# Where the input is normed, and which engine copies the wide chunks out of PSUM, in a one-layer hybrid attention and state-space step

**Trace summary.** One profiled execution on the slowest core, in us unless ns is written; L12 is line 12 of the kernel. 1 busy time (PEld: TensorE's weight loads), 2 busy tenths in 40 slices (PEclk: granted clock), 3 DMA queues, 4 the chain that ended last, 5 costly groups with the idle time before them and its releaser, 6 DMA issues.

```text
span 796.7 us, 15515 instructions; the slowest of 8 cores (789.6 to 796.7 us)
## 1 busy us (share of the span) xinstructions
PE 765.6 (96%) x6457; PEld 742.6 (93%) x6457; DVE 415.9 (52%) x892; ACT 324.0 (41%) x541; POOL 142.7 (18%) x80
## 2 busy tenths in 40 slices
PE   2898999999999999999999999999999999999996
PEld 2787999999999999999999999999989999999995
DVE  3566878668778778768675211333431355111102
ACT  4665476557554666547665212434211321000100
POOL 1421121121112112111004335344000012000001
PEclk9998999999999999999999999999999999999998
DMA  8812344244243233132345225995587695888870
GB/s 211 273 60 69 104 135 132 80 133 135 80 133 128 71 99 101 55 97 64 100 131 157 80 80 174 300 273 174 159 279 249 204 314 161 280 284 281 290 242 29
DMA packets 46421, 127.47 MB, mean 160 GB/s; under 512 B 4736, under 2 KB 17824, under 8 KB 46240
## 3 DMA queue, kind: packets, MB, share of 16 engines
q1 hardware_dynamic: 45872, 125.32, 50.6%
q10 hardware_dynamic: 480, 1.16, 0.4%
HBM read 122.02 MB, written 11.16 MB: 167 GB/s over the span
## 4 chain that ended last, share of the span: by engine, by line
PE 91%; DVE 3%; DMA 2%; issue 1%; POOL 1%; ACT 0%; SPq 0%; POOLq 0%
PE ps L858 32%; PE ps L862 15%; PE ps L864 14%; PE ps L863 14%; PE ps L904 4%; PE ps L869 2%; DMA xloc<-x_loc_dram 2%; PE ps L922 1%; PE ps L918 1%; DVE cacc L1451 1%; PE ps L905 1%; PE ps L1007 1%; PE ps L743 1%; PE ps L815 1%; PE ps L986 1%
## 5 line engine op out<-in xcount | busy, mean ns | idle before, releaser
L862 PE MATMUL ps<-hH,wH 128*128 128x344 f32 (+3 forms) x648 | 209.3, 323 | 0.0
L864 PE MATMUL ps<-hH,wL 128*128 128x344 f32 (+3 forms) x648 | 203.8, 315 | 0.0
L863 PE MATMUL ps<-hL,wH 128*128 128x344 f32 (+3 forms) x648 | 203.7, 314 | 0.0
L526 POOL TENSOR_TENSOR wL<-wraw,wH 128x1024 fp32r<-128x1024 f32 x47 | 116.3, 2476 | 301.4 <-ACT wH L520 301.1
L862 PEld LDWEIGHTS ps<-hH,wH 128*128 128x128 f32 x648 | 122.2, 189 | 2.9 <-issue 0.4
L864 PEld LDWEIGHTS ps<-hH,wL 128*128 128x128 f32 x648 | 122.2, 189 | 0.0
L863 PEld LDWEIGHTS ps<-hL,wH 128*128 128x128 f32 x648 | 122.1, 189 | 0.0
L1451 DVE SCALAR_TENSOR_TENSOR cacc<-craw,par,cacc 128x1035 f32<-128x1035 f32 (+1 forms) x72 | 113.5, 1576 | 5.7 <-ACT cacc L1206 3.9
L858 PE MATMUL ps<-mixs,wraw 128*128 128x136 f32 x784 | 91.4, 279 | 0.0
L858 PEld LDWEIGHTS ps<-mixs,wraw 128*128 128x128 f32 x784 | 91.1, 190 | 0.1
L858 PE MATMUL ps<-ownh,wraw 128*128 128x136 f32 x704 | 90.9, 284 | 0.0
(11 more groups left out here) (297 smaller groups left out, 1065.0 us busy)
## 6 DMA issues: line engine op xcount, KB each, us to landing
wraw<-w_stream_dram SPq DMA_DIRECT2D x186, 512.0 KB, 4.8
dr<-cum_scr SPq DMA_DIRECT2D x16, 328.0 KB, 3.6
xloc<-x_loc_dram SPq DMA_DIRECT2D x2, 1376.0 KB, 17.0
vraw<-cache_dram SPq DMA_DIRECT2D x9, 256.0 KB, 10.4
kt<-keys_dram SPq DMA_DIRECT2D x4, 512.0 KB, 6.8
kvs_out<-cache_dram SPq DMA_DIRECT2D x2, 992.0 KB, 7.3
xloc<-x_loc_dram SPq DMA_DIRECT2D x2, 688.0 KB, 12.1
sT<-state_ssm_dram SPq DMA_DIRECT2D x16, 64.0 KB, 3.5
```

Of the source, the lines that this page charges most:

```text
L526: eng.tensor_tensor(wL[u % RAW][:, :], wraw[u % RAW][:, :], wH[i % SPL][:, :].bitcast(F32), ALU.subtract).then_inc(w_lo if i else w_lo0, 1)
L862: pe.matmul(bank(q), wh, sH[:, k, lo:hi], start=k == 0, stop=False)
L863: pe.matmul(bank(q), wh, sL[:, k, lo:hi], start=False, stop=False)
L864: mm = pe.matmul(bank(q), wl, sH[:, k, lo:hi], start=False, stop=end)
```

**Starting point.**

| what | value |
|---|---|
| time before, median of 2 (lowest, highest) | 803.7 us (797.56, 809.83) |
| profiled execution, time | 798.49 us |
| its span, slowest core (fastest core) | 796.7 us (789.6 us) |
| busy: TensorE, VectorE, ScalarE, GpSimd | 765.6, 415.9, 324.0, 142.7 us |
| TensorE before its first product | 15.07 us |
| longest waits of TensorE: first low part of the input, squares by GpSimd, `te`, `de` | 15.1, 3.6, 2.1, 1.3 us |
| VectorE's multiplying copies into the convolution rows (68) | 34.0 us, mean 501 ns |
| ScalarE's high parts of weights (48), GpSimd's low parts (47) | 49.8, 116.3 us |

**Task.**

```python
def rmsnorm(x, w):
    xf = x.astype(jnp.float32)
    y = xf * lax.rsqrt(jnp.mean(xf * xf, axis=-1, keepdims=True) + RMS_EPS)
    return (y * w.astype(jnp.float32)).astype(x.dtype)

def layer(x, kv_past, conv_prev, ssm_prev, p):
    h = rmsnorm(x, p['pre_mix_norm'])
    u = h @ p['w_in']
    qkv, z, xbc, dt_raw, gate_raw = split_in(u)
    ...
    conv_in = jnp.concatenate([conv_prev.astype(x.dtype), xbc], axis=1)
    conv = p['conv_b']
    for i in range(CONV_W):
        conv = conv + conv_in[:, i:i + l] * p['conv_w'][i]
    conv = jax.nn.silu(conv)
    ...
    dt = jax.nn.softplus(dt_raw.astype(jnp.float32) + p['dt_bias'].astype(jnp.float32))
    ...
```

**Patch.** The input is multiplied in place by `rs` and the norm weight before it is split; the sums of squares are made per piece with all 128 columns of `ones`, the dt product is made from the split normed input in three chunks, and ScalarE copies the chunks of the kinds B, C, x, k0 and k12. VectorE copies the others, now without a factor.

```diff
+ON_DVE = "zgqbaouvd"
+TAKEN = []
+_n = {"act": 0, "dve": 0}
+for _c in CHUNKS:
+    _e = "dve" if _c[0] in ON_DVE else "act"
+    _n[_e] += 1
+    TAKEN.append((_e, _n[_e]))
...
-TAKES[0], TAKES[1], TAKES[2] = [], [], [0, 1, 2]
...
-_at(3, "dt1")
-_at(4, "dt1v", 0)
-_at(4, "dt1v", 1)
-_at(5, "dt1v", 2)
...
-_at(chunk_of("C", 1) + 3, "dt2")
+_at(chunk_of("B", 0), "dt1")
...
+_at(chunk_of("C", 1) + 1, "dt2")
...
-STEPS = []
+STEPS = [("sum", 0), ("sum", 1), ("sum", 2), ("dtc", 0), ("sum", 3)]
 for _q in range(NC):
-    if _q == 2:
-        STEPS.append(("sum",))
+    if 1 <= _q < 3:
+        STEPS.append(("dtc", _q))
...
 GpSimd
+            def low_hidden(c):
+
+                for i, s in enumerate((slice(KD // 2, H_POOL), slice(0, KD // 2))):
+                    pool.wait_ge(hH_done, 2 * c + i + 1)
+                    pool.tensor_tensor(hL[:, s, normed(c)], xloc[:, s, normed(c)], hH[:, s, normed(c)].bitcast(F32),
+                                       ALU.subtract).then_inc(hL_pool, 1)
...
 TensorE
-                            mm = pe.matmul(X[0][32 * g:32 * g + 32, dst], ones[:, 0:32], sq[k // 4][:, k % 4, cols], start=k == 0, stop=k == KD - 1)
...
-                            mm = pe.matmul(X[4][32 * g:32 * g + 32, dst], wdtn[:, k * SH:(k + 1) * SH], xloc[:, k, cols], start=k == 0, stop=k == KD - 1)
+            def step_sum(c):
...
+                        mm = pe.matmul(X[c][:, 0:width(c)], ones, sq[half][:, k, 0:width(c)], start=half == 0 and k == 0,
+                                       stop=half == 1 and k == KD // 2 - 1)
...
+            def step_dtc(c):
...
+                    pe.matmul(dst, wh, hH[:, k, cols], start=k == order[0], stop=False)
+                    pe.matmul(dst, wh, hL[:, k, cols], start=False, stop=False)
+                    mm = pe.matmul(dst, wl, hH[:, k, cols], start=False, stop=k == order[-1])
...
 ScalarE
+                act.wait_ge(mm_done, q + 1)
+                if kind in "CBx":
...
+                    ins = act.copy(row[:, CW - 1 + lo:CW - 1 + last], b[:, 0:last - lo])
...
 VectorE
-                        dve.scalar_tensor_tensor(out=hL[:, k, piece(c)], in0=xloc[:, k, piece(c)], scalar=norms[:, k:k + 1],
-                                                 in1=hH[:, k, piece(c)].bitcast(F32), op0=ALU.mult, op1=ALU.subtract).then_inc(hL_done, 1)
...
+                for c in range(len(NORM)):
+                    cols = normed(c)
+                    dve.wait_ge(rs_sqrt, c + 1)
+                    dve.reciprocal(rs[:, cols], rs[:, cols]).then_inc(rs_done, 1)
+                    dve.wait_ge(rs_done, c + 1)
+                    for k in [*range(KD // 2, KD), *range(KD // 2)]:
+                        dve.scalar_tensor_tensor(out=xloc[:, k, cols], in0=xloc[:, k, cols], scalar=norms[:, k:k + 1], in1=rs[:, cols],
+                                                 op0=ALU.mult, op1=ALU.mult).then_inc(xn_done, 1)
+
+                    dve.wait_ge(hH_done, 2 * c + 1)
+                    dve.tensor_tensor(hL[:, last, cols], xloc[:, last, cols], hH[:, last, cols].bitcast(F32), ALU.subtract).then_inc(hL_dve, 1)
...
-                ins = dve.tensor_tensor(row[:, CW - 1 + lo:CW - 1 + last], b[:, 0:last - lo], rs[:, lo:last], ALU.mult)
```

More of the change, by code:

```diff
@@ L550, in token_tile, with columns, normed, width @@
             return a[:, i * P:(i + 1) * P] if i < NT else a[:, DEC:DEC + DS]
[L552 to L557, removed]
+        def columns(c):
+            return slice(c * CH, (c + 1) * CH)
+        def normed(c):
+            return slice(*NORM[c])
+        def width(c):
+            return NORM[c][1] - NORM[c][0]
         def rows(a, n):
@@ L575, in load_unit @@
                 sp.dma_start(wraw[u % RAW][:, :], t["w_stream"][u]).then_inc(raw_in[u % RAW], 16)
+            sp.dma_start(ones, t["consts"][:, P:2 * P]).then_inc(ones_in, 16)
             sp.dma_start(par[:, :], t["par"]).then_inc(par_in, 16)
-            for c in range(len(PIECES)):
-                sp.dma_start(xloc[:, :, piece(c)], t["x_loc"][:, :, piece(c)]).then_inc(x_in[c], 16)
-                if c == 0:
+            for c in range(len(NORM)):
+                sp.dma_start(xloc[:, :, normed(c)], t["x_loc"][:, :, normed(c)]).then_inc(x_in[c], 16)
+                if c == 1:
+                    sp.dma_start(wdt[:, :], t["w_dt"]).then_inc(wdt_in, 16)
+                elif c == 2:
                     load_unit(0)
[L582 to L585, removed]
             sp.dma_start(consts[:, 0:P], t["consts"][:, 0:P]).then_inc(const_in, 16)
             sp.dma_start(consts[:, 2 * P:], t["consts"][:, 2 * P:]).then_inc(const_in, 16)
-            for u in range(2, RAW):
+            for u in range(1, RAW):
+                if u == RAW - 1:
+                    sp.wait_ge(ss_mm, 2 * len(NORM))
                 load_unit(u)
@@ L669, in _ @@
         def _(pool):
[L670 to L673, removed]
-            pool.wait_ge(wdt_in, 16)
-            pool.wait_ge(par_in, 16)
-            pool.tensor_tensor(wdtn[:, :].rearrange("p (k h) -> p k h", k=KD), wdt[:, :].rearrange("p (k h) -> p k h", k=KD),
-                               norms[:, 0:KD].unsqueeze(2).to_broadcast([P, KD, SH]), ALU.mult).then_inc(wdtn_done, 1)
+            def low_hidden(c):
[3 more added lines that the diff above has]
+                                       ALU.subtract).then_inc(hL_pool, 1)
+            pool.memset(craw[0][:, :], 0.0).then_inc(pads, 1)
+            pool.memset(craw[1][:, :], 0.0).then_inc(pads, 1)
+            pool.wait_ge(wdt_in, 16)
+            pool.tensor_copy(wdtH[:, :], wdt[:, :]).then_inc(wdt_hi, 1)
+            pool.wait_ge(wdt_hi, 1)
+            pool.tensor_tensor(wdtL[:, :], wdt[:, :], wdtH[:, :].bitcast(F32), ALU.subtract).then_inc(wdt_split, 1)
+            low_hidden(0)
+            low_hidden(1)
+            low_part(pool, SPLIT_UNITS[0])
+            low_hidden(2)
+            low_hidden(3)
             for i in range(1, SPL - 1):
                 low_part(pool, SPLIT_UNITS[i])
+            pool.wait_ge(xn_done, KD * len(NORM))
+            pool.tensor_copy(ownh[:, :, 0:P], xloc[:, :, OWN0:SEQ:RES])
+            pool.tensor_copy(ownh[:, :, P:NO], xloc[:, :, SEQ:LT]).then_inc(ownh_done, 1)
             def step_chunk(q):
@@ L746, in step_rsb @@
[L746 to L761, removed]
-                            mm = pe.matmul(X[4][32 * g:32 * g + 32, dst], wdtn[:, k * SH:(k + 1) * SH], xloc[:, k, cols], start=k == 0, stop=k == KD - 1)
+            def step_sum(c):
+                if c == 0:
+                    pe.wait_ge(ones_in, 16)
+                for half in range(2):
+                    if half == 1 and c < 2:
+                        pe.wait_ge(sq_dve, c + 1)
+                    else:
+                        pe.wait_ge(sq_act, c + 1 if c < 2 else 2 * c - 1 + half)
+                    for k in range(KD // 2):
+                        mm = pe.matmul(X[c][:, 0:width(c)], ones, sq[half][:, k, 0:width(c)], start=half == 0 and k == 0,
+                                       stop=half == 1 and k == KD // 2 - 1)
+                    mm.then_inc(ss_mm, 1)
@@ new lines, in step_dtc @@
+            def step_dtc(c):
+                pe.wait_ge(wdt_split, 1)
+                dst, cols = X[c][0:SH, 0:CH], columns(c)
+                n = next(i for i, (_, hi) in enumerate(NORM) if hi == cols.stop)
+                order = [*range(KD // 2, KD), *range(KD // 2)]
+                for k in order:
+                    if k == KD // 2:
+                        pe.wait_ge(hL_pool, 2 * n + 1)
+                    elif k == H_POOL:
+                        pe.wait_ge(hL_dve, n + 1)
+                    elif k == 0:
+                        pe.wait_ge(hL_pool, 2 * n + 2)
+                    wh, wl = wdtH[:, k * SH:(k + 1) * SH], wdtL[:, k * SH:(k + 1) * SH]
+                    pe.matmul(dst, wh, hH[:, k, cols], start=k == order[0], stop=False)
+                    pe.matmul(dst, wh, hL[:, k, cols], start=False, stop=False)
+                    mm = pe.matmul(dst, wl, hH[:, k, cols], start=False, stop=k == order[-1])
@@ L767, in step_dt1 @@
                 pe.wait_ge(const_in, 32)
[L768 to L772, removed]
+                pe.wait_ge(dt_raw, 3)
+                for i in range(NT + 1):
+                    r = slice(i * P, min((i + 1) * P, LT))
+                    mm = pe.transpose(X[3][0:r.stop - r.start, i * SH:(i + 1) * SH], dtT[:, r], ident[0:SH, 0:SH])
+                mm.then_inc(dt_tr, 1)
             def step_dt2():
-                pe.wait_ge(dt_dve, 16)
+                pe.wait_ge(dt_dve, 15)
                 full = du[:, :, :].rearrange("p t h -> p (t h)")
-                pe.matmul(X[0][:, 0:(NT + 1) * SH], tri, full, start=True, stop=True).then_inc(cum_mm, 1)
-                pe.matmul(X[1][:, 0:(NT + 1) * SH], stri, full, start=True, stop=False)
-                pe.matmul(X[1][:, 0:(NT + 1) * SH], ones, de[:, :, :].rearrange("p t h -> p (t h)"), start=False, stop=True).then_inc(cum_mm, 1)
```

(112 more changed lines are left out.)

237 lines of the change are left out of this document (59 added, 178 removed).

**Predicted.** The prediction took TensorE to bound the kernel; 6 to 8 us lost at the start and 2 to 5 us in the dt chain made 8 to 13 us on 798.5 us, so 809 us, range 801 to 822.

**Outcome.** The edit cost 2.1% of the run time.

The kernel after takes 813.78 us (median of 11 runs, 811.21 to 831.23); the ratio to the kernel before is 1.0211, 95% interval 1.0182 to 1.0239. (In some runs of both kernels one die had a lower clock, and the ratio leaves them out.) Against a kernel before of about 796 us that is 16.8 us. So the change makes the kernel slower, by about 2.1%, with the 2% mark inside the interval.

The account below looks back on a forecast made before the run.

Parts of the forecast that it names:

- The bound and the steady stage: From 120 to 240 us TensorE is busy throughout; moving the wide copies (34.0 us) to ScalarE counts for nothing.
- The named danger: Wide chunks: ScalarE's copies fall behind, TensorE waits for banks, kernel takes 820 us; slower by over 2% given 0.25.
- The added work: First 70 us: sums of squares and dt product add about 13 us on TensorE, partly filling its 15.1 us wait.
- The start: Up to the third chunk's end: done at 55 to 58 us against 49.6 us before, 6 to 8 us lost.
- The chain: Before the first products: square, sum, root, reciprocal, norm and split run serially, replacing the early start; 6 to 8 us lost.
- The decay step: The dt chain, one block on VectorE with its sums asked for two chunks earlier, adds 2 to 5 us.
- the likeliest case: Whole kernel: 809 us, from 8 to 13 us added to 798.5 us; within 2% given 0.72.

**Why the prediction missed.**

The main cause of the slowdown is that every product now waits for the norm of its input, with more work for TensorE and a longer chain in the place of its head start. Take the first product of C, the first of the fourth chunk, as a mark, and the first product of kind k12 as a second one (medians of the eight cores). At the second mark the kernel after is 16.4 us late (497.7 against 481.3 us), and 13.5 us of these are there at the first (58.2 against 44.7 us). The kernel before ran its first two chunks from about 14 to 30 us on the raw input, while the last pieces were still being loaded and squared. With only the sum moved ahead of these chunks in the kernel before, the fourth chunk began at 54.6 us, 9.9 us late, and the kernel had a ratio of 1.0115, 9.2 us, where the whole change has 1.0211.

That is not a fixed price of norming first. The kernel after with cheaper sums of squares, a third of the dt products and no multiplies by the factor still starts no chunk before the factor is known, and its fourth chunk begins at 47.3 us, 10.9 us earlier than in the kernel after and 2.7 us behind the kernel before. The 9.9 and the 10.9 us together are more than the 13.5: they overlap, and no run shares the loss out between the lost head start on one side and the added work and chain on the other. The rest of the loss, some 3 us, is made in the decay step behind it.

- **The bound and the steady stage: right.** The forecast counted nothing for moving the wide copies. TensorE stays busy for all 240 us from 120 to 360 us, and with the copies of the wide chunks given back to VectorE the kernel takes 812.55 us, ratio 1.0210 against 1.0211. The named danger, ScalarE's queue holding up PSUM banks so that the kernel takes 820 us, did not come.
- **The added work: too small, and wrong in where it would hide.** About 13 us more were forecast, and that TensorE's busy time rose by 14.8 us is luck. The dt product was sized well (11.5 us forecast, 11.4 measured). The sums were not: forecast 13.5 us against 5.80 us before, measured 17 us (16.6 to 17.6 on the eight cores, since the first of them runs at the lower clock) against 4.2 us, the 5.80 us being those of one late core. That makes about 18 us more ahead of the fourth chunk. The busy time hides it, because the first two chunks, which took 15 us before, most of it at the lower clock, now need some 8 us. The forecast let part of the work fill the 15.1 us in which TensorE waits for data. It doesn't: the first sum starts at 14.25 us, since it needs the same data. What it fills is most of the stretch from 14 to 30 us, which the first two chunks had used.
- **The start: the step that failed.** The forecast was that the third chunk is done, and so the fourth begins, at 55 to 58 us, against 49.6 us before, 6 to 8 us lost. Measured are 58.2 against 44.7 us, 13.5 us lost. The first figure was nearly right. The second was not the kernel's but one core's: the profiled core of the kernel before was the slowest, its TensorE had waited 3.6 us for the squares of a late last piece, and its sums behind that wait took 5.80 us at a granted clock of 0.50 for more than half of them, against 4.2 us on the others. That put it 4.9 us behind the median core and hid as much of the loss. Without it the term would still have been short, by 0.6 to 2.6 us. On core 0 of the same execution that wait is missing (TensorE's waits, total, times, longest):

```profile
PE ps L797 <- DVE hL L1358: 15.3, 1, 15.3
PE ps L869 <- DVE te L1439: 2.1, 1, 2.1
```

  The views by core showed it before the change: seven cores had spans of 789.6 to 793.4 us, and only this one 796.7 us. A late input of that kind is hidden in the kernel after, since its fourth chunk begins at 57.2 to 59.6 us on all cores.
- **The chain: right that it is serial, its weight misjudged.** The chain is what a piece of the input passes through before its products: square, sum, root, reciprocal, multiply and split. Leaving out the 32 multiplies by the factor alone took 1.9 us off, cutting TensorE's sums and dt product alone 1.6 us, both together 8.7 us (at the first product of kind k12). The forecast laid the pieces of the chain behind each other without asking whether TensorE's own work was as long; it was. Of the single terms, the reciprocal (2.3 us, read from one that has 288 elements and not the 297 of the forecast) and the multiplies of a 344-column piece (5.35 us forecast, 5.08 measured) were sized well; GpSimd's two low parts of such a piece took 5.96 us together, where the forecast had 2.48 us for one, the time of another operation, a square.
- **The decay step, the sums that turn the dt product into decays: inside its term.** 2 to 5 us were forecast; 4.9 us are lost by the transposes of B and 2.0 come back behind them, where the kernel before had its own stretch at a lower clock. The form of it was not foreseen: after a wait of 2.5 us the step took 8.1 us in the median core, most of it at a granted clock of 0.50, where the kernel before took 3.0 us. It holds 12 added small products, and no run shares the 5 us out between these and the clock. Putting the step back two chunks later, in its old form, did not repair this but put the first product of kind k12 another 5 us later: ScalarE's part of it fell behind the convolution, TensorE waited 9.8 us for it, and it ran at the lower clock behind that wait.

As a number: the range held the median (813.78 us in 801 to 822), but the likeliest case, a loss of 10.5 us on 798.5 us, is under the 16.8 us of the measured ratio. The base was 2 to 3 us high, since it was the run with the late core, and that brought the forecast of 809 us nearer to 813.78 us than its terms deserve.

**What to carry to other kernels.**

Before a factor is moved ahead of the products that it commutes with, look at what TensorE does while the factor is being made: the order "multiply first, scale at the copy" filled the time of a load with chunks, and taking only that away cost 9 us. Look also at what is put there instead: with shorter sums and no multiplies the first mark was lost by 2.7 us and not by 13.5 us. A baseline position must come from the median core, not from the slowest one that the page shows, since a wait that only one core has is hidden by a longer chain, and the loss then looks smaller than it is. And when two paths of equal length run side by side, cut both in one experiment: the single cuts (1.6 and 1.9 us) tell almost nothing of the pair (8.7 us).

**What the hardware showed beside that.**

**TensorE's first products run at the lower clock, ahead of the trace's first clock record.** In the kernel before, on core 7, the timeline has these products of 172 columns (start, length):

```profile
20.90 0.42 PE L797 MATMUL ps<-hH,wH 128*128 128x172 f32 x1
21.12 0.42 PE L798 MATMUL ps<-hL,wH 128*128 128x172 f32 x1
```

They follow each other every 0.21 us. With the sum put first, the same products stand behind 5.9 us of sums (core 5):

```profile
42.39 0.28 PE L797 MATMUL ps<-hH,wH 128*128 128x172 f32 x1
42.50 0.27 PE L798 MATMUL ps<-hL,wH 128*128 128x172 f32 x1
```

Every 0.11 us, twice as fast. The rows of both stretches print a granted clock of 1.00, but the first has no clock record behind it: on core 7 of the kernel before the records of the trace begin at 27.3 us, and a row ahead of them prints 1.00. The spacing changes there: products of 344 columns stand 0.29 us apart up to 26.9 us and 0.16 us from 27.4 us on. So from its first product at 15.07 us to 27.3 us TensorE ran at the lower of its two levels, 1.2 against 2.4 GHz, though it was busy nearly all the time. In the kernel after, on core 4, the first sum (16 records of 172 columns) took 4.94 us and the fourth (16 of 344 columns, twice as many) 4.4 us, and the records begin at 19.9 us. This is part of why the lost head start costs 9 to 10 us and not the 15 us that the two chunks took: they ran slowly there.

The Trainium skill, page "TensorE: Matmul & The Clock Gate", section "Seeing it yourself", warns that such clock records "have been observed to be unreliable". Where this trace has a record, the spacing agrees with it: on core 7 of the kernel before, a stretch recorded at 0.50 ends at 81.9 us, and products of 344 columns stand 0.29 us apart up to 81.8 us and 0.16 us from 82.0 us on.

**A two-input operation of VectorE waits for GpSimd's to end.** Core 4 of the kernel after, VectorE and then GpSimd:

```profile
65.48 0.46 DVE L1427 TENSOR_TENSOR dl<-dl,drr 128x288 f32<-128x288 f32 x1
...
66.31 2.64 DVE L1429 TENSOR_TENSOR du<-du,de 128x288 f32<-128x288 f32 x1
...
66.23 2.41 POOL L522 TENSOR_TENSOR wL<-wraw,wH 128x1024 fp32r<-128x1024 f32 x1 [6.59 <-ACT wH L516]
```

The same shape takes 0.46 us alone and 2.64 us when it starts just behind GpSimd's low part, which ends at 68.64 us, 0.3 us ahead of VectorE's end; 2.2 us of the decay chain are this. It is no part of the loss to speak of, as the kernel before has such a pair too: on core 7 an operation of the same shape took 2.10 us from 64.97 us, behind a low part of GpSimd from 64.30 to 66.76 us. The Trainium skill, page "SBUF — State Buffer", section "Who interferes with whom", says that a VectorE instruction with two SBUF inputs contends with a GpSimd instruction that reads SBUF, over shared ports that are held as an exclusive lock. Both pairs agree with it.
